# A hybrid decoder layer on eight cores: output pieces of the fifth to seventh query block placed within the next block, opening loads and feed-forward weight loads laid out anew

## The diff under test

Four things. (1) The four opening w_ada chunks are loaded by GpSimd's queue straight into bf16 tiles, all at once and ahead of W1; the f32 tiles and the casts are gone; the four x tiles come right behind the small loads, and the opening work of VectorE and ScalarE is put in another order. (2) The cap of 0.42 holds for query blocks 1 to 4 alone, so blocks 5, 6 and 7 take all the output pieces of the block before; `fin` and `yst` pieces move by some places, and x2 of the first feed-forward block is later. (3) In the first feed-forward block ten pieces go to a step, the loads of g4, u4, d1, g5 and u5 are issued at `f` steps 0, 2, 4, 6 and 7, and Wd groups 2 to 5 one step after the last `op`. (4) The second block's x2 and h2 pieces move from the `d` steps to `f` steps 17 to 21 and `d` steps 2 to 5.

```diff
+F_AT = {0: ("g", 4), 2: ("u", 4), 4: ("d", 1), 6: ("g", 5), 7: ("u", 5)}
 SQ = [0, 3, 8, 13]
+SQ0 = [5, 8, 11, 13]
...
-        self.x6_load = {k6 + 4: [0, 1], k6 + 9: [2], k6 + 12: [3]}
-        self.x6 = {k6 + 7: 0, k6 + 10: 1, k6 + 13: 2, k6 + 16: 3}
+        self.x6_load = {k6 + 4: [0, 1], k6 + 12: [2], k6 + 14: [3]}
+        self.x6 = {k6 + 11: 0, k6 + 13: 1, k6 + 19: 2, k6 + 21: 3}
...
-        self.out_done = max(st[2] for st in self.steps if st[0] == "f" and st[1] == 0 and st[3])
+        self.out_done = max(st[2] for st in self.steps if st[0] == "f" and st[1] == 0 and any(p[0] == "op" for p in st[3])) + 1
...
+        if ("yst", 5) in fill:
+            fill.remove(("yst", 5))
         total = sum(COST[p[0]] for p in fill)
-        if si > 0:
+        if 0 < si < 5:
             total = min(total, FILL * n)
+        if fill[-1][0] == "fin":
+            total -= COST["fin"]
         done, used = 0, 0.0
         for i, u in enumerate(its):
-            now = []
+            now = [("yst", 5)] if (si, i) == (6, LOOK + 1) else []
             while done < len(fill) and used < total * min(i + 1, n) / n - 1e-6:
-                if fill[done][0] == "yst" and i < LOOK:
+                if fill[done][0] == "yst" and i < LOOK or fill[done][0] == "yg" and si == 6 and i < LOOK + 5:
                     break
...
             if si == 0:
-                n = 8
-                now, late = late[:n], late[n:]
+                now, late = late[:10], late[10:]
+                if jj in (17, 18, 20, 21):
+                    now = now + [("x2", 1, (17, 18, 20, 21).index(jj))]
...
-                if si == 0:
-                    if hf == 0:
-                        now = [("x2", 1, j)]
-                    elif j == 3:
-                        now = [("h2", 1, c2) for c2 in range(4)]
+                if si == 0 and 2 <= 2 * j + hf < 6:
+                    now = [("h2", 1, 2 * j + hf - 2)]
...
-    m.waf = [sb("waf0", VZ, 4096), sb("waf1", VZ + 16384, 4096), sb("waf2", R3, 4096)]
-    m.wab = [sb("wab0", R5, 4096, BF16), sb("wab1", R6, 4096, BF16)]
+    m.wab = [sb("wab0", R5, 4096, BF16), sb("wab1", R6, 4096, BF16), sb("wab2", R3, 4096, BF16), sb("wab3", R3 + 8192, 4096, BF16)]
...
+    for ch in range(4):
+        g.e.dma_start(out=m.wab[ch].rearrange("p (c n) -> p c n", c=8), in_=dr["w_ada"][:, ch * 512:(ch + 1) * 512].rearrange("(c p) n -> p c n", p=128)).then_inc(
+            *S.l_mod[ch].land(0))
...
-    for gi, (c0, n) in enumerate(GROUPS):
-        g.wait_ge(S.l_waf[2], 2)
-        if gi >= 2:
-            g.wait_ge(S.l_waf[0], 3)
-        g.e.dma_start(out=m.W1v[:, :, c0:c0 + n], in_=dr["w1"][:, c0:c0 + n].rearrange("(c p) n -> p c n", p=128)).then_inc(*S.l_w1[gi].land(0))
-        if gi == 1:
-            for j in range(3):
-                x_stat(0, j)
+    w1_load(0)
+    for j in range(3):
+        x_stat(0, j)
+    w1_load(1)
+    w1_load(2)
     x_stat(0, 3)
+    w1_load(3)
+    w1_load(4)
     ada_load(0)
...
-    g.wait_ge(S.weighed, 63)
-    for w in (("g", 4), ("u", 4), ("d", 1), ("g", 5), ("u", 5)):
-        load_w(w)
     for p in P.pool_rest:
         piece(p)
+    g.wait_ge(S.weighed, 63)
     for st in P.steps:
         si = st[1]
         now = st[-1]
+        if st[0] == "f" and si == 0 and st[2] in F_AT:
+            load_w(F_AT[st[2]])
...
+    q.wait_ge(S.l_w1[1], 0)
+    for n in range(4, 7):
         x_load(n)
```

More of the change, by code:

```diff
@@ L105, in bcast, with squares_at @@
     return bass.AP(v.tensor, v.offset, [list(v.ap[0])] + [list(d) for d in dims])
+def squares_at(sb):
+    return SQ if sb else SQ0
 def on_act(p):
@@ L186, in follow_up @@
                 if p[0] == "op" and p[3:] == (1, 3):
-                    self.pool_at.setdefault(k + 2, []).append(p)
+                    self.pool_at.setdefault(k + 2 * (si < 7), []).append(p)
                 elif p == ("yst", 5):
@@ L192, in follow_up @@
                 elif p[0] == "yst":
-                    self.pool_at.setdefault(k + 1, []).append(p)
+                    self.pool_at.setdefault(k + (si < 7), []).append(p)
                 elif p[0] == "fin":
                     for hf in range(2):
-                        self.pool_at.setdefault(k + 2 + hf, []).append(p + (hf,))
-                    self.sp_at.setdefault(k + 4, []).append(p)
+                        self.pool_at.setdefault(k + (2 + hf) * (si < 7), []).append(p + (hf,))
+                    self.sp_at.setdefault(k + (4 if si < 7 else 1), []).append(p)
                 elif p[0] == "qr":
                     self.pool_at.setdefault(k + 2, []).append(p)
+                    if p[3] == 1:
+                        self.sp_at.setdefault(k + 2, []).append(p)
                 elif p[0] == "o":
@@ L248, in stage_a @@
     slots = []
-    for c2 in range(4):
-        P.sit(("t", 0, c2), X, "x")
+    for c2, b in enumerate((4, 5, 6, 3)):
+        P.sit(("t", 0, c2), (b,), "first")
     for sb in range(NSB):
@@ L315, in out_pieces @@
             lst += [("op", si, j, hf, q) for q in range(4)]
-            if hf == 0 and j > 0:
-                lst.append(("fin", si, j - 1))
+            if hf == 1 and j > 0:
+                lst.insert(len(lst) - 2, ("fin", si, j - 1))
             if hf == 0 and j + 2 < 4:
@@ L347, in woven @@
     lst = []
-    while o and o[0][0] == "op" and o[0][4] > 0:
+    while o[:1] and any(p[0] == "op" and p[4] > 0 for p in o[:2 if o[0][0] == "fin" else 1]):
         lst, o = lst + o[:1], o[1:]
@@ L352, in woven @@
         n = 1
-        while o[:1] and o[0][0] == "op" and n < len(o) and o[n - 1][4] < 3:
+        while o[:1] and o[0][0] == "op" and n < len(o) and (o[n - 1][0] == "fin" or o[n - 1][4] < 3):
             n += 1
@@ L444, in fill_banks @@
             if p[0] == "o":
-                held[P.seat[p][0]] = k + 3
+                held[P.seat[p][0]] = k + 6
 def step_banks(P, steps):
@@ L659, in __init__ @@
         self.l_G2b = sig("l_G2b")
-        self.l_waf = sigs("l_waf", 3)
+        self.l_mod = sigs("l_mod", 4)
         self.l_x = sigs("l_x", 3)
@@ L874, in latent_q @@
         return cq
+    pe.wait_ge(S.act_did, "scb")
     for ch in range(4):
-        pe.wait_ge(S.dve_did, "wab", ch)
-        pe.wait_ge(S.act_did, "wab", ch)
-        w = m.wab[ch % 2]
+        if ch == 3:
+            for c2 in range(4):
+                piece(("t", 0, c2))
+        pe.wait_ge(S.l_mod[ch], 0)
+        w = m.wab[ch]
         for q in range(4):
@@ L883, in pe_program @@
         x.then_inc(*S.made.tick("mod", ch))
-    for c2 in range(4):
-        piece(("t", 0, c2))
     for sb, i, j, g, pieces in P.slots:
@@ L1134, in normal @@
         x.then_inc(*S.act_took.tick("o", sb, j))
[L1136 to L1142, removed]
     a.wait_ge(S.l_cT, 0)
     run(m.scb, m.cT, AF.Silu).then_inc(*S.act_did.tick("scb"))
-    cast(0)
-    cast(1)
+    for j in range(3):
+        squares(0, j)
     a.wait_ge(S.dve_did, "k1t")
@@ L1156, in act_program @@
     run(m.Ct, m.kk2, AF.Sin).then_inc(*S.act_did.tick("sint"))
-    for j in range(3):
-        squares(0, j)
-    cast(2)
+    squares(0, 3)
     a.wait_ge(S.dve_did, "k2f")
@@ L1163, in act_program @@
     run(m.fN, m.kk1[:, 0:512], AF.Sin, scale=-1.0).then_inc(*S.act_did.tick("sinf"))
-    cast(3)
-    squares(0, 3)
     for c2 in (1, 3):
@@ L1180, in act_program @@
                 piece(p)
-        if sb < 7 and i in SQ:
-            squares(sb + 1, SQ.index(i))
+        if sb < 7 and i in squares_at(sb):
+            squares(sb + 1, squares_at(sb).index(i))
     z_second(*late.pop())
@@ L1278, in sm, with sine_angles @@
         return m.smallc[:, SM[nm] + i:SM[nm] + i + n]
-    def angles(nm, n, ang):
-        k1, k2, red = m.kk1[:, 0:n], m.kk2[:, 0:n], m.red[:, 0:n]
+    def sine_angles(nm, n, ang):
+        k1, red = m.kk1[:, 0:n], m.red[:, 0:n]
         own(ts(k1, ang, 1.0 / (2 * PI), ALU.mult, MAGIC, ALU.add), nm, 1)
@@ L1286, in angles, with cosine_angles @@
         ts(k1, k1, -3.14159, ALU.max, 3.14159, ALU.min).then_inc(*S.dve_did.tick("k1" + nm))
+    def cosine_angles(nm, n, ang):
+        k2, red = m.kk2[:, 0:n], m.red[:, 0:n]
         own(ts(k2, ang, 1.0 / (2 * PI), ALU.mult, 0.25, ALU.add), nm, 5)
@@ L1292, in angles @@
         ts(k2, k2, -3.14159, ALU.max).then_inc(*S.dve_did.tick("k2" + nm))
[L1294 to L1300, removed]
     def scale_tokens(sb, j):
@@ L1579, in dve_program @@
     v.e.memset(m.Sf, 0.0).then_inc(*S.dve_did.tick("consts"))
[L1580 to L1583, removed]
     v.wait_ge(S.l_posk, 0)
@@ L1587, in dve_program @@
     own(tt(m.ang.rearrange("p (t f) -> p t f", t=32), bcast(m.posf, [[1, 32], [0, 48]]), bcast(sm("invt", 0), [[0, 32], [1, 48]]), ALU.mult), "ang", 0)
-    cast(0)
-    angles("t", 1536, m.ang)
-    cast(1)
+    sine_angles("t", 1536, m.ang)
+    v.wait_ge(S.l_ident, 0)
+    cp(m.identb, m.identf).then_inc(*S.dve_did.tick("identb"))
+    for j in range(3):
+        scale_tokens(0, j)
+    cosine_angles("t", 1536, m.ang)
+    v.wait_ge(S.l_tri, 0)
+    cp(m.trib, m.trif)
```

(39 more changed lines are left out.)

## The computation

```python
mod = (jax.nn.silu(c) @ w_ada[l] + b_ada[l])[:, None, :]      # (B,1,6D)
sh1, sc1, g1, sh2, sc2, g2 = jnp.split(mod, 6, axis=-1)
h = rmsnorm(x, pre_norm_mix[l]) * (1.0 + sc1) + sh1
z = h @ w_in[l]                                             # (B,S,2208)
cq, ckv, kpe, rq, rk, rv, rg = jnp.split(z, offsets, axis=-1)
y_mla = rmsnorm(mla_group(cq, ckv, kpe, ...), mla_out_norm[l])   # causal attention, 8 heads of 64+32
y_ret = retention_group(rq, rk, rv, rg, positions, ret_gn_gain[l])
mix = jnp.concatenate([y_mla, y_ret], axis=-1) @ w_out[l]    # (B,S,D)
x = x + g1 * rmsnorm(mix, post_norm_mix[l])
h = rmsnorm(x, pre_norm_ffn[l]) * (1.0 + sc2) + sh2
f = (jax.nn.silu(h @ w_gate[l]) * (h @ w_up[l])) @ w_down[l]     # hidden width 2816
x = x + g2 * rmsnorm(f, post_norm_ffn[l])
```

## Baseline

| | before |
|---|---|
| median of 3 runs | 2031.48 us (2030.83 to 2034.22) |
| the profiled execution's own time | 2027.16 us |
| span of its slowest core | 2025.6 us (cores 2019.2 to 2025.6) |
| TensorE matmul busy | 1861.6 us (92%) |
| ScalarE busy | 941.5 us (46%) |
| VectorE busy | 826.1 us (41%) |
| GpSimd busy | 617.6 us (30%) |
| DMA | 190.42 MB, mean 94 GB/s |

### Profiler output for the unedited kernel

One profiled execution on the slowest core, in us unless ns is written; L12 is line 12 of the kernel. 1 busy time (PEld: TensorE's weight loads), 2 busy tenths in 40 slices (PEclk: granted clock), 3 DMA queues, 4 the chain that ended last, 5 costly groups with the idle time before them and its releaser, 6 DMA issues.

```text
span 2025.6 us, 37775 instructions; the slowest of 8 cores (2019.2 to 2025.6 us)
## 1 busy us (share of the span) xinstructions
PE 1861.6 (92%) x13536; PEld 968.8 (48%) x13536; DVE 826.1 (41%) x1729; ACT 941.5 (46%) x1433; POOL 617.6 (30%) x944
## 2 busy tenths in 40 slices
PE   0899999978999999999789789999999999999998
PEld 0455555545555555555434344444444444444443
DVE  6466666776233445555546223122221312222111
ACT  3456555467999999888722112121221212121111
POOL 2355555622312334454634230110202021120202
PEclk9999999998999999999999899999999999999999
DMA  9876652240311623434493631120202112020201
GB/s 259 157 193 158 136 135 93 77 95 33 112 54 48 133 77 100 117 109 118 112 223 125 148 125 42 42 83 1 103 23 84 42 53 73 22 94 11 83 1 63
DMA packets 90542, 190.42 MB, mean 94 GB/s; under 512 B 7928, under 2 KB 38264, under 8 KB 90360
## 3 DMA queue, kind: packets, MB, share of 16 engines
q1 hardware_dynamic: 61448, 157.80, 24.0%
q0 software_dynamic: 28912, 30.21, 10.5%
HBM read 164.98 MB, written 51.12 MB: 107 GB/s over the span
## 4 chain that ended last, share of the span: by engine, by line
PE 78%; DMA 6%; ACT 5%; issue 4%; DVE 3%; POOL 3%; SPq 1%; POOLq 0%; DVEq 0%; ACTq 0%
PE bank L710 41%; PE bank L995 15%; PE bank L927 10%; PE bank L956 4%; ACT PT L1008 4%; PE bank L854 4%; PE bank L716 3%; DMA Wd<-wd 1%; DMA waf<-w_ada 1%; DMA wadab<-w_ada 1%; DMA x_scr<-xt 1%; DMA xt<-x 1%; SPq L1993 1%; DMA yg<-yg_scr 0%; POOL gs L1685 0%
## 5 line engine op out<-in xcount | busy, mean ns | idle before, releaser
L1008 ACT ACTIVATE PT<-bank 128x1024 bf16<-128x1024 f32 x528 | 510.3, 1022 | 46.5 <-PE bank L927 33.6
L927 PE MATMUL bank<-Q,KT 96*128 96x512 bf16 (+3 forms) x1152 | 318.7, 365 | 30.5 <-ACT PT L1008 22.0
L710 PE MATMUL bank<-h2T,Wg 128*128 128x512 bf16 x1408 | 336.4, 383 | 1.4 <-DVE h2T L1264 1.4
L710 PE MATMUL bank<-h2T,Wu 128*128 128x512 bf16 x1408 | 333.2, 380 | 0.0
L1008 ACT ACTIVATE sgt<-bank 128x512 bf16<-128x512 f32 x176 | 105.1, 597 | 468.8 <-PE bank L710 465.9
L995 PE MATMUL bank<-Wd,h1T 128*128 128x512 bf16 x1408 | 309.2, 382 | 12.9 <-DMA Wd<-wd 12.9
L1259 DVE TENSOR_TENSOR h1T<-bank,sgt 128x512 bf16<-128x512 f32 x176 | 121.6, 691 | 408.9 <-PE bank L710 405.8
L710 PE MATMUL bank<-W,hT 128*128 128x512 bf16 (+2 forms) x1280 | 261.6, 354 | 2.6 <-ACT hT L1008 1.8
L956 PEld LDWEIGHTS bank<-V,PT 128*128 128x128 bf16 x4224 | 198.9, 98 | 125.2 <-issue 17.2
L995 PEld LDWEIGHTS bank<-Wd,h1T 128*128 128x128 bf16 x1408 | 138.2, 98 | 182.6 <-issue 18.8
L956 PE MATMUL bank<-V,PT 128*128 128x65 bf16 x4224 | 217.4, 194 | 7.9 <-DVE ym L1259 3.8
(11 more groups left out here) (175 smaller groups left out, 1855.4 us busy)
## 6 DMA issues: line engine op xcount, KB each, us to landing
xt<-x SPq DMA_DIRECT2D x64, 512.0 KB, 4.9
xf<-x_scr SPq DMA_DIRECT2D x60, 512.0 KB, 3.2
x_scr<-xt SPq DMA_DIRECT2D x32, 512.0 KB, 2.9
out<-xf SPq DMA_DIRECT2D x32, 512.0 KB, 2.6
waf<-w_ada SPq DMA_DIRECT2D x4, 2048.0 KB, 20.7
wadab<-w_ada POOLq DMA_DIRECT2D x8, 1024.0 KB, 16.3
yg_scr<-yn SPq DMA_DIRECT2D x32, 256.0 KB, 2.3
yg<-yg_scr SPq DMA_DIRECT2D x32, 256.0 KB, 4.0
```

The source lines that it names most:

```text
L710: x = pe.e.matmul(out, lhsT=l, rhs=r, start=i == 0, stop=i == len(lst) - 1)
L927: x = pe.e.matmul(ps[2 * (k % 2) + b][:, o:o + 512 - c0], lhsT=m.KT[t][0:96, h * 512 + (kb % 4) * 128:h * 512 + (kb % 4 + 1) * 128], rhs=m ...
L1008: return a.e.activation(out=out, in_=in_, func=func, **kw)
```

## Expected

Bounds: DMA in the opening, mostly TensorE in the last query blocks, a wait for late Wd loads in the first feed-forward block. Terms -7, -15, -4, -6, +4 sum to -28 us: 2003 us, 8 in 10 between 1988 and 2020.

## Timing with the edit

Run time stayed within half a per cent, down by 0.43%.

The changed kernel takes 2022.1 us (median of five) against 2030.8 us before: the ratio is 0.9957 (95% interval 0.9945 to 0.9970), or 8.8 us less. The profiled execution took 2024.37 us, the span of its slowest core (core 1) 2022.8 us, the others 2010.0 to 2019.8. Ratios leave out executions in which some cores ran at a clearly lower granted clock; that leaves one run of the kernel with all query blocks capped, and of the kernel with the last quarters held back seven, two of them with two cores at 0.97, which widens its interval.

A forecast was written before the change was run, and what follows sets the result against it.

The forecast's parts named there:

- the output matmuls that move fill gaps (-6) and wait a little on their moves (+4): Query blocks: moved output matmuls cost TensorE the same anywhere, fill idle gaps (-6 us), but evictions and yg/x moves add +4.
- Weight loads, -15 and -4: First feed-forward block: early Wd loads end the 12.9 us wait and some lowered clock (-15 us); earlier x2/h2 pieces, -4.
- The opening, -7: Opening: bf16 w_ada drops casts and buffer waits, but W1 stands behind 8 MB; part of 9.3 us idle returns, -7.
- The other side: Opening and query blocks: W1 delayed 20 us, packed blocks stall 25 us on short chains, giving 2050 us; slower 0.06.

## Looking back

### Why the forecast of 28 us less was wrong

The direction was right, the size was not: 8.8 us less (0.9957) where 28 were forecast. **Main cause.** The change closes the hole before the Wd products, where TensorE waited for late Wd loads, and spends most of that in the last query block. The hole, in the `d` steps (products with Wd) of the first feed-forward block, gave 22.0 us (61.8 to 39.8). The last query block has ten items and took 17.4 us; with all 32 output quarters (pieces of the product with Wo) of the block before put into it, it takes 51.6 us, with TensorE idle for 19.8. With the cap on pieces put back for this one block, so that 30 quarters go into the feed-forward steps again, the kernel took 0.9896 of the time before instead of 0.9957: the block fell to 22.9 us, the first feed-forward steps took 14.4 us more, and the hole stayed shut. That run shows both that the last block is where the gain was lost, some 12 of the 19 us by which the forecast was missed, and that closing the hole did not need its pieces.

**The step that failed: the output matmuls that move fill gaps (-6) and wait a little on their moves (+4).** Query blocks 6 and 7 and the first 22 feed-forward steps (`f`, gate and up products) took 191.9 us before and 209.3 after, and block 5 took 52.4 both times: +17.4 us where -2 was forecast. That these matmuls cost TensorE the same wherever they stand was nearly right: from block 5 to these steps its matmul time grew by 4.5 us (216.6 to 221.1), about as much as the lower clock took (an estimate from the granted clock of the traces: half of the time in which TensorE worked at the level of 1.2 GHz is 7.8 us before and 12.4 after). But its idle time there did not fall by some us; it rose by 12.9 us (27.7 to 40.6), in the last block alone by 16.0. I took the idle time of block 6 and of a stretch of the feed-forward steps, and did not ask whether the block that receives most has gaps: the last one had 3.8 us idle before. What TensorE waits for there are the chains of other engines ahead of the moved pieces. In the chain of waits of the changed kernel's slowest core, the last block reads:

```profile
1024.47 1.03 POOL sv L1677
...
1025.66 0.50 DVE ygb L1262
...
1026.29 1.86 PE bank L726 x16
...
1035.67 1.46 POOL xt L1677
...
1037.20 8.04 DMA x_scr<-xt
...
1045.30 8.89 DMA xt<-x
...
1054.39 1.26 POOL xt L1677
...
1055.74 0.61 ACT mo L1019
...
1056.44 0.70 DVE bst L1538
...
1057.59 0.17 DVE ym L1258
```

Two chains stand here. The first is short: row statistics on GpSimd (sv), the scaled rows on VectorE (ygb), then the transposes. No older output quarters are left to put beside it, because all of them are already done; before, quarters of the block before stood there. With the last eight quarters of blocks 5 and 6 each held back to stand over this chain in the block after, and as many pieces in the last block as before, that block went from 51.6 to 46.0 us, and no wait for ygb was left in the slowest core's list: this chain is shown to be a part, not the whole. The second is the ring of two x row buffers: the store of a finished row (8.04 us) and the load of the next (8.89 us) must land before GpSimd can add; ScalarE's eviction and VectorE's statistics (bst) wait behind it, and the attention result ym, which TensorE needs next, waits behind bst. The moves are slow there (a store's median over the kernel is 2.9 us) while two weight loads of 1024 KB are under way. This second chain is read from the trace of one core; it was not taken away by itself.

The Trainium skill, page "TensorE: Matmul & The Clock Gate", section "Architectural detail: the array is 16× 32×32, not 1× 128×128", states that the queues of ScalarE and VectorE are strict FIFO. By that rule ym waits behind bst though its own input is ready; the trace agrees: TensorE's last product ahead of ym ended at 1052.8 us, bst waited 5.3 us for ScalarE and began at 1056.44, ym starts at 1057.59 behind it, and TensorE's wait for ym was 5.3 us.

**Weight loads, -15 and -4.** Right, and a little small: the `d` steps gave 22.0 us (17.4 of them idle time, the rest mostly the lower clock) and the `f` steps of the second block another 2.0, all clock, since TensorE was never idle there; 24 for the 19 forecast. As the forecast had it, the earlier issue needs fewer pieces left in these steps. With the new load order and ten pieces to a step, but all old pieces left in the feed-forward steps, the kernel took 0.9969 of the time before, 6.3 us less: the last Wd load went out 18.4 us before the first Wd product, 8.2 us of waiting were left, and the `f` steps grew by 5.7 us. In the changed kernel it goes out 41.6 us before, and no wait is left. The cap that is lifted in blocks 5 and 6 is what pays: from block 5 to the first Wd products the stages took 296.8 us with all query blocks but the first capped (one run), 286.9 us with the last alone capped, and 301.5 with none of these three capped. So lifting the cap in blocks 5 and 6 gains 9.9 us in these stages, and lifting it in the last block loses 14.6.

**The opening, -7.** The casts of w_ada go, but the W1 loads stand behind 8 MB of w_ada in one queue: that reason was right, the remainder too large. The first product with W1 starts 9.2 us earlier, but TensorE then waits 9.2 us (core 1) for W1 groups, and the first token block takes 6.8 us more; at the end of stage A 2.0 us are left, and 3.9 in the kernel with the opening's change alone, which took 0.9985 of the time before, 3.0 us less. DMA was full (0.92 of the time before, 1.02 after, in the first 45 us), and the same f32 bytes are read: over the first 130 us the packets of the two queues take 0.86 of the engines' time before and 0.88 after. The profile counts fewer bytes after (259 and 175 GB/s in the first 45 us), because a chunk of w_ada that is cast on its way counts 1024 KB, and 2048 KB as f32. Another order of the same bytes moves the wait and hardly shortens it; order and cast were not tried apart.

**What the sum left out, +5.** The first query block takes 126.8 us instead of 121.5, because a PSUM bank is kept for six items instead of three after each `o` piece (a product of the retention part); with three again it took 122.1 us. Most of the difference is not waiting (idle 18.4 against 17.0 us) but the lower clock, by the same estimate 9.5 against 5.9 us. The whole kernel took 0.9947 with that, an interval that overlaps the change's own, so the 5 us are shown for the stage and not for the total.

**The other side.** The prediction named "the packed query blocks stall on their short chains for 25 us" as the way to a slower kernel. Blocks 6 and 7 and the steps after lost 17.4 us net: two thirds of that case came, and it belonged in the sum. The other half of it, W1 20 us late, did not come: W1 starts 9.2 us earlier.

### What to carry to other kernels

Before moving work into a stage, count what the stage itself has to run beside it: a block of 17 us cannot hide the chains of 32 output quarters, and the idle time of its neighbours says nothing of it. Leave some independent pieces of the older block to stand over each new block's chain of statistics, scaling and transposes. When a hole is closed by an earlier load, look at the time from the last issue to the first use (here 7.8, 18.4 and 41.6 us, with waits of 12.9, 8.2 and 0 us, for loads that land some 22 us after their issue) rather than at the order of the issues.

### What the runs showed of the hardware

A standstill in these blocks is paid for twice. In the last query block the granted clock was 0.81 on the slowest core, with single waits of over 5 us, while the first Wd products ran at 1.00 once their waits were gone (the clock was 0.73 in the stretch of the hole). Half of the time in which TensorE worked at the lower level of 1.2 GHz, an estimate from the clock of the traces, is 5.9 us on the mean core in the last block, beside the 19.8 us idle, and 2.5 us beside 8.3 when that block was capped again. And the row moves of 512 KB, 2.9 us and 4.6 us in the median over the kernel, took 8.0 and 8.9 us on one core beside two weight loads. In that block the six cores took 49.0 to 53.0 us, and 22.8 to 23.0 us with the block capped. That the row moves make this spread is not shown.
